# Forgetting attention with its logits formed in both orders: one for the row maximum, one for the exponentials

### Which function is being tuned?

```python
def _forgetting_attention(q, k, v, f_pre, g_q, g_k):
    ...
    qh = _rmsnorm(heads(q), g_q)
    kh = _rmsnorm(heads(k), g_k)
    vh = heads(v)
    c = jnp.cumsum(jax.nn.log_sigmoid(f_pre.astype(jnp.float32)), axis=1).transpose(0, 2, 1)
    scale = F_HEAD_DIM ** -0.5
    for start in range(0, L, Q_BLOCK):
        end = min(start + Q_BLOCK, L)
        logits = jnp.einsum('bhtd,bhsd->bhts', qh[:, :, start:end], kh[:, :, :end]).astype(jnp.float32) * scale
        logits = logits + c[:, :, start:end, None] - c[:, :, None, :end]
        mask = np.arange(start, end)[:, None] >= np.arange(end)[None, :]
        logits = jnp.where(mask, logits, -jnp.inf)
        p = jax.nn.softmax(logits, axis=-1).astype(vh.dtype)
        outs.append(jnp.einsum('bhts,bhsd->bhtd', p, vh[:, :, :end]))
    ...
```

### What was edited?

Logits are formed twice. With tokens on partitions (`row`), VectorE adds the forget term and takes the maximum in one instruction that writes back to PSUM; these logits are used for nothing else. The maxima of two heads are turned into rows and spread over all partitions by a matmul (`turn`, `spread`). With keys on partitions (`score`), VectorE adds the key's forget sum and the spread, negated maximum (`shift`), ScalarE exponentiates, and the result is the weights operand of the product with the values as it is. A column of ones behind the values of each head gives the sum of the exponentials. GpSimd makes the masked copies for the diagonal blocks. Queries and keys are now both scaled over the whole width in the mLSTM stage by `HeadUnits`: squares, sums over heads on 16 rows, root, one reciprocal, a spread by matmul and 16 products. There the mLSTM keeps 1 bank for its cast row (2 before) and 3 for its scores (4 before). The transposes of the exponentials, their copies, `stage_head_scale`, `KeyScale` and the eight idle matmuls (`WARM`) are gone. `stage_mixer_in` turns the forget sums into columns (`ccol`) too. `OUT_STEPS` places the nine steps of the mLSTM's output norm at heads instead of units.

In the diff, cut to its core, removed lines of the attention stage are left out (they stand in the listing above).

```diff
--- before.py
+++ after.py
...
             nc.vector.tensor_copy(acol[0:META, 0, :], turn_ps[0:META, 0:4])
             nc.vector.tensor_copy(emcol[:, :, :], turn_ps[:, 32:48].rearrange("p (j h) -> p j h", h=4))
+            nc.vector.tensor_copy(ccol[:, 1:, :], turn_ps[:, 64 + HF:64 + 5 * HF].rearrange("p (j h) -> p j h", h=HF))
+            nc.vector.tensor_copy(ccol[0:META, 0, :], turn_ps[0:META, 64:64 + HF])
...
+    TILES = [n for pair in range(HF // 2) for n in (4 + pair, pair)]
+    UNITS = [(n, half) for n in TILES for half in range(2)]
...
+    def square(self, act, n):
+        if n >= 4:
+            act.wait_ge(self.summed, n - 3)
+        self.nc.scalar.activation(self.sq[:, n % 4, :], self.qk[:, n, :], ACT.Square).then_inc(self.squared, 1)
+    def total(self, pe, n):
+        pe.wait_ge(self.squared, n + 1)
+        at = C_HEADS + HB - 2 - self.first_row(n)
+        for half in range(2):
+            last = self.nc.tensor.matmul(self.ps[half][0:2 * HF, 0:HALF2], self.core.e[:, at:at + 2 * HF], self.sq[:, n % 4, half * HALF2:(half + 1) * HALF2],
+                                         start=n == 0, stop=n == HF - 1)
+        last.then_inc(self.summed, 1)
+    def root(self, act):
+        act.wait_ge(self.summed, HF)
+        for half in range(2):
+            self.nc.scalar.activation(self.rt[:, half, :], self.ps[half][0:2 * HF, 0:HALF2], ACT.Sqrt, bias=self.core.eps[0:2 * HF, 1:2]).then_inc(self.rooted, 1)
+    def gains(self, dve):
+        v, pairs = self.core.v, self.core.c[0:2 * HF, C_IDENT:C_IDENT + 2 * HF]
+        self.nc.vector.tensor_copy(self.pick[:, :, :, :], pairs.rearrange("p (n two) -> p n two", two=2).unsqueeze(3).to_broadcast([2 * HF, HF, 2, DF]))
+        self.nc.vector.scalar_tensor_tensor(self.g[:, :], v[:, V_FQK:V_FQK + 1], 8.0, v[:, V_FQK + 1:V_FQK + 2], ALU.mult, ALU.mult).then_inc(self.gained, 1)
+    def invert(self, dve):
+        dve.wait_ge(self.rooted, 2)
+        self.nc.vector.reciprocal(self.rt[:, :, :], self.rt[:, :, :]).then_inc(self.inverted, 1)
+    def spread(self, pe, u):
+        n, half = self.UNITS[u]
+        row = self.first_row(n)
+        if u == 0:
+            pe.wait_ge(self.inverted, 1)
+        if u >= 2:
+            pe.wait_ge(self.scaled, u - 1)
+        rows = self.pick[:, row // 2, :, :].rearrange("p two d -> p (two d)")
+        self.nc.tensor.matmul(self.ps[u % 2][:, 0:HALF2], rows, self.rt[:, half, :], start=True, stop=True).then_inc(self.cast, 1)
+    def scale(self, dve, u):
+        n, half = self.UNITS[u]
+        if u == 0:
+            dve.wait_ge(self.gained, 1)
+        dve.wait_ge(self.cast, u + 1)
+        part, by = self.part(n, half), self.ps[u % 2][:, 0:HALF2]
+        if n >= 4:
+            self.nc.vector.scalar_tensor_tensor(part, part, self.g[:, 0:1], by, ALU.mult, ALU.mult).then_inc(self.scaled, 1)
+        else:
+            self.nc.vector.tensor_tensor(part, part, by, ALU.mult).then_inc(self.scaled, 1)
...
@@ -2166,9 +2204,10 @@
     rows_landed = nc.alloc_semaphore("ml_rows_landed")
     with core.stage() as ctx:
         ew = sb(nc, ctx, "ml_ew", [P, 2, o])
-        pm = banks(nc, ctx, "ml_pm", 2)
-        psc = banks(nc, ctx, "ml_ps", 4)
+        pm = banks(nc, ctx, "ml_pm", 1)[0]
+        psc = banks(nc, ctx, "ml_ps", 3)
         po = banks(nc, ctx, "ml_po", 2)
+        units = HeadUnits(nc, core, ctx, fqk)
         block = core.open_block(ctx)
         @block.sync
...
+            def scores(h):
+                if h:
+                    pe.wait_ge(shifted, N * h)
+                nc.tensor.matmul(pm[:, :], core.r[0:HM, R_SEL + h * P:R_SEL + (h + 1) * P], mrow[:, META:], start=True, stop=True).then_inc(cast, 1)
                 for j, (rows, c, t0) in enumerate(S_TILES):
                     u = h * N + j
-                    if u >= 4:
-                        pe.wait_ge(weighted, u - 3)
-                    nc.tensor.matmul(psc[u % 4][0:rows, 0:T - t0], qk[:, HM + h, c:c + rows], qk[:, h, META + t0:T2], start=True, stop=True).then_inc(scored, 1)
+                    if u >= 3:
+                        pe.wait_ge(weighted, u - 2)
+                    nc.tensor.matmul(psc[u % 3][0:rows, 0:T - t0], qk[:, HM + h, c:c + rows], qk[:, h, META + t0:T2], start=True, stop=True).then_inc(scored, 1)
+            def mix(h):
                 for i in range(TT):
                     u = h * TT + i
                     if u >= 2:
@@ -2198,32 +2239,81 @@
                         last = nc.tensor.matmul(po[u % 2][:, 0:DM + 1], e(h, j, i * P - t0, P), v[0:rows, j, h, :], start=(j == 0), stop=(j == i + 1))
                     last.then_inc(mixed, 1)
+            scores(0)
+            for n in range(4):
+                units.total(pe, n)
+            mix(0)
+            for n in range(4, HF):
+                units.total(pe, n)
+            scores(1)
+            mix(1)
+            scores(2)
+            for u in range(0, 4):
+                units.spread(pe, u)
+            mix(2)
+            for u in range(4, 8):
+                units.spread(pe, u)
+            scores(3)
+            for u in range(8, 12):
+                units.spread(pe, u)
+            mix(3)
+            for u in range(12, 16):
+                units.spread(pe, u)
         @block.vector
...
+            def weigh(h):
                 for j, (rows, c, t0) in enumerate(S_TILES):
                     u = h * N + j
                     dve.wait_ge(scored, u + 1)
                     dve.wait_ge(expd, u + 1)
                     if j:
                         dve.wait_ge(masked, h * TT + j)
-                    nc.vector.scalar_tensor_tensor(e(h, j), psc[u % 4][0:rows, 0:T - t0], DM ** -0.5, e(h, j), ALU.mult, ALU.mult).then_inc(weighted, 1)
+                    nc.vector.scalar_tensor_tensor(e(h, j), psc[u % 3][0:rows, 0:T - t0], DM ** -0.5, e(h, j), ALU.mult, ALU.mult).then_inc(weighted, 1)
+            units.gains(dve)
+            for h in range(HM):
+                shift(h)
+                weigh(h)
+                if h == 1:
+                    units.invert(dve)
+                for u in range(8 * (h - 2), 8 * (h - 1)) if h >= 2 else ():
+                    units.scale(dve, u)
...
+            units.square(act, 2)
+            units.square(act, 3)
+            take(0)
+            for n in range(4, HF):
+                units.square(act, n)
+            exp(1)
+            units.root(act)
+            take(1)
+            for h in range(2, HM):
+                exp(h)
+                take(h)
...
-def stage_forgetting_attention(nc, core, qk, v, rq, negc, y, beside):
+MAIN = META + P * (TT - 1)
+ROW_UNITS = [[(h, i, part) for i, parts in ((0, (0,)), (1, (0,)), (2, (0,)), (3, (1, 2))) for part in parts for h in (2 * pair, 2 * pair + 1)]
...
+def stage_forgetting_attention(nc, core, qk, v, negc, ccol, tables, y, beside):
...
+        negd = sb(nc, ctx, "fa_negd", [P, HF, T])
...
+        def beside_rows(h):
+            if h not in ROWS_BESIDE:
+                return []
+            pair, a, b = ROWS_BESIDE[h]
+            return [10 * pair + n for n in range(a, b)]
+        def portion(rows, j):
+            return rows[len(rows) * j // N:len(rows) * (j + 1) // N]
...
+            def mask_cast(h):
+                if h == 0:
+                    pool.wait_ge(up_loaded, 16)
+                pool.wait_ge(cast_copied, h + 1)
+                if h >= 2:
+                    pool.wait_ge(shifted, N * (h - 1))
+                nc.gpsimd.tensor_tensor(bd[:, h % 2, :].rearrange("p (i t) -> p i t", i=TT), bm[:, h % 2, :].rearrange("p (i t) -> p i t", i=TT),
+                                        negup[:, :].unsqueeze(1).to_broadcast([P, TT, P]), ALU.add).then_inc(cast_masked, 1)
+            def mask_diagonal(h):
+                nc.gpsimd.tensor_tensor(negd[:, h, :].rearrange("p (i t) -> p i t", i=TT), negc[:, h, META:].rearrange("p (i t) -> p i t", i=TT),
+                                        core.e[:, C_NEGDIAG:C_NEGDIAG + P].unsqueeze(1).to_broadcast([P, TT, P]), ALU.add).then_inc(diagonal, 1)
+            for h in range(4):
+                mask_diagonal(h)
+            for h in range(HF):
+                mask_cast(h)
+                if h < 4:
+                    mask_diagonal(4 + h)
+                if h == 4:
+                    out.root(pool)
         @block.tensor
...
+            def row(n):
+                h, i, part = order[n]
+                if n >= 3:
+                    pe.wait_ge(row_read, n - 2)
+                a, b = ((0, META + P * (i + 1)), (0, MAIN), (MAIN, T2))[part]
+                nc.tensor.matmul(rb[n % 3][:, 0:b - a], qk[half(h), h // 2, META + i * P:META + (i + 1) * P], qk[half(h), 4 + h // 2, a:b],
+                                 start=True, stop=True).then_inc(row_ready, 1)
+            def turn(pair):
+                pe.wait_ge(topped, pair + 1)
+                if pair:
+                    pe.wait_ge(cast_copied, 2 * pair)
+                for i in range(TT):
```

(163 more changed lines are left out.)

221 lines of the change are left out of this document (65 added, 156 removed).

### Where does the old version spend its time?

The page is one execution under the profiler, slowest core; times in us unless marked ns, Lnnn a source line. Parts: engine busy times, 40 slices in busy tenths (PEclk is TensorE's granted clock), DMA queues, the critical chain, the costliest instruction groups (busy, mean ns, idle before and its releaser), DMA issues. The chain is left out here.

```text
span 3143.4 us, 31729 instructions
## 1 busy us (share of the span) xinstructions
PE 2513.9 (80%) x10649; PEld 1759.3 (56%) x10649; DVE 1811.6 (58%) x3538; ACT 976.6 (31%) x2413; POOL 1153.0 (37%) x1001
## 2 busy tenths in 40 slices
PE   6998998898999888999998799976001337999995
PEld 5667888776867777986676544432001235444442
DVE  5664333543212841613562779887877779555555
ACT  4532333223122532423322233332003777111111
POOL 0003233432422123000002266655666643555554
PEclk9999998999998989899658899988555558999998
DMA  3221000222322012221002699998999875999998
GB/s 124 81 68 41 14 14 16 81 82 68 107 70 91 1 41 68 82 81 55 4 1 87 244 363 360 328 354 323 349 375 367 333 287 192 405 402 396 397 398 316
DMA packets 215791, 586.63 MB, mean 187 GB/s; under 512 B 21968, under 2 KB 75632, under 8 KB 215376
## 3 DMA queue, kind: packets, MB, share of 16 engines
q0 software_dynamic: 110592, 402.70, 34.1%
q1 hardware_dynamic: 105040, 181.94, 16.7%
HBM read 582.38 MB, written 2.20 MB: 186 GB/s over the span
## 5 line engine op out<-in xcount | busy, mean ns | idle before, releaser
L2902 POOL DMA_INDIRECT expert_weights<-in_peer_u,expert_ids x384 | 371.6, 968 | 207.2 <-issue 108.1
L3187 PE MATMUL ex_lone<-expert_weights,ex_diag 128*128 128x512 f32 x512 | 246.7, 636 | 65.1 <-ACT ex_diag L3059 47.2
L2962 DVE CUSTOM_DVE_ANT_0 expert_weights<-expert_weights,ex_lone 128x1024 f32<-128x1024 f32 x244 | 282.3, 1217 | 25.2 <-issue 25.2
L3217 PE MATMUL qu_qp<-weights_raw,expert_weights 128*128 128x512 f32 x512 | 244.9, 600 | 7.4 <-DMA weights_raw<-in_peer_v 6.3
L3217 PE MATMUL qu_sp<-weights_raw,expert_weights 128*128 128x512 f32 x512 | 240.6, 592 | 0.0
L3048 ACT ACTIVATE ex_small<-expert_dots 128x1 f32<-128x1 f32 x256 | 51.1, 200 | 558.8 <-DVE expert_dots L2962 496.2
L3187 PEld LDWEIGHTS ex_lone<-expert_weights,ex_diag 128*128 128x128 f32 x512 | 102.2, 204 | 198.7 <-issue 194.8
L2902 POOL DMA_INDIRECT expert_weights<-in_peer_v,expert_ids x128 | 125.6, 981 | 138.4 <-PE ex_lone L3187 74.0
L3217 PEld LDWEIGHTS qu_qp<-weights_raw,expert_weights 128*128 128x128 f32 x512 | 92.1, 189 | 142.8 <-issue 74.9
L3217 PEld LDWEIGHTS qu_sp<-weights_raw,expert_weights 128*128 128x128 f32 x512 | 97.3, 190 | 122.5 <-issue 122.5
L2962 DVE CUSTOM_DVE_ANT_0 expert_weights<-expert_weights,ex_build 128x1024 f32<-128x1024 f32 x122 | 142.0, 1217 | 32.0 <-ACT ex_build L3112 14.2
(11 more groups left out here) (541 smaller groups left out, 6642.0 us busy)
## 6 DMA issues: line engine op xcount, KB each, us to landing
weights_raw<-in_peer_v SPq DMA_DIRECT2D x128, 512.0 KB
weights_raw<-in_a_w_in SPq DMA_DIRECT2D x24, 1024.0 KB
weights_raw<-in_b_w_in SPq DMA_DIRECT2D x16, 1024.0 KB
weights_raw<-in_w_in SPq DMA_DIRECT2D x14, 1024.0 KB
weights_raw<-in_peer_query SPq DMA_DIRECT2D x11, 1024.0 KB
weights_raw<-in_a_w_out SPq DMA_DIRECT2D x8, 1024.0 KB
weights_raw<-in_b_w_out SPq DMA_DIRECT2D x8, 1024.0 KB
expert_weights<-in_peer_u,expert_ids POOLq DMA_INDIRECT x384
```

The lines of the kernel that those rows point to most:

```text
L2902: nc.gpsimd.indirect_dma_start(out=row, out_offset=None, in_=table, in_offset=bass.IndirectOffsetOnAxis(ap=ids[:, tile, s:s + 1], axis=0)) ...
L2962: nc.vector.tensor_tensor_reduce(u, u, row, 1.0, 0.0, ALU.mult, ALU.add, dot[:, tile % 2, s:s + 1]).then_inc(dotted, 1)
L3187: last = nc.tensor.matmul(acc[FIRST][half][:, :], diag[:, s % DIAGS, :], v_row(FIRST, s)[:, half * 512:(half + 1) * 512], start=False, sto ...
L3217: last = nc.tensor.matmul(acc[tile][half][:, :], w_t[:, k, b, :], v_block(b)[:, half * 512:(half + 1) * 512], start=False, stop=b == BLOCK ...
```

### How fast was the old version?

| | before |
|---|---|
| time, median of 3 runs | 3032.32 us (3031.31 to 3033.37) |
| span of the profiled execution | 3143.4 us |
| PE, PEld, DVE, ACT, POOL busy over the span | 80%, 56%, 58%, 31%, 37% |
| mLSTM stage | about 1451 to 1498 us |
| forgetting attention | about 1498 to 1656 us |

### What happened to the run time?

Run time stayed within half a per cent, up by 0.48%.

| | before | changed |
|---|---|---|
| time, median of 9 runs | 3031.31 us | 3044.42 us |
| ratio, 95% interval | | 1.0048 (1.0036 to 1.0059) |
| PE, DVE, ACT, POOL busy, us | 2513.9, 1811.6, 976.6, 1153.0 | 2509.0, 1797.9, 963.5, 1168.7 |

The changed kernel is slower by about 13 us. The profiled execution of the kernel before had a span of 3143 us against 3031 us timed, with the excess in the expert stage; that of the changed kernel has 3041.5 us.

A forecast was written before the change was run, and what follows sets the result against it. The prediction took TensorE at the low clock to bound the attention, and TensorE to be nearly full in the mLSTM. Attention -33 us (to about 124 us) and mLSTM +19 us gave -14 us, hence 3018 us, range 2985 to 3055.

The forecast's parts named there:

- That TensorE bounds the attention of the kernel before, at the low clock: Attention before: 32 units take 132 us, with PE 126.3 us busy at a mean clock of 0.52.
- That the wide score blocks bring the clock back in each head, as in the mLSTM: Attention: wide score blocks restore the clock (mLSTM 0.87 on average), so 8 heads take about 13 us each.
- That dropping VectorE's and ScalarE's steps would help: Attention: transposes, their copies and many small VectorE steps with waits go, within a saving of 33 us.
- The opening of the attention, 12 us: Start of the attention: ten row units, turn, cast and mask take 12 us; the opening before takes 25 us.
- The nine steps of the mLSTM's output norm on VectorE, 8 us that nothing covers: Attention: norm steps add 8 us uncovered, beside 12 us of opening and 8 heads of about 13 us.
- The scaling in the mLSTM, 19 us given back: mLSTM stage: sixteen sums and sixteen spreads cost 16 us, roots and last products 2 to 3 us: 19 us.
- The strongest way to the other side: Attention: clock stays at 0.5 as PE waits for VectorE; 180 us, total about 3074 us; chance of slower overall 0.25.

The follow-up runs named there:

- a second trace of the old order: The kernel before with only its table of constants in DRAM 128 columns wider, against the kernel before: ratio 0.9998 (0.9983 to 1.0013), trace span 3028.1 us.

### Why was the prediction wrong?

The change was forecast to save 14 us (3018 us) and cost 13 us (3044.42 us against 3031.31 us, ratio 1.0048 with 1.0036 to 1.0059). The time lies inside the stated range of 2985 to 3055 us, on the other side of the kernel before.

**The cause of the measured outcome.** Scaling queries and keys in the mLSTM stage, where TensorE is already full, costs more than the attention gets back. With that scaling left out of the changed kernel the mLSTM stage took 41.6 us instead of 67.0 us. The attention took 146.4 us instead of 158.7 us in the kernel before. 25.4 us given and 12.3 us taken is a loss of 13 us; a second trace of the old order has 23.5 us given and 11.4 us taken, 12 us. Of the miss of 26 us against the forecast, by that trace, 21.6 us are the attention, which was to save 33 us and saved 11.4, and 4.5 us are the mLSTM, which was to lose 19 us and lost 23.5.

**That TensorE bounds the attention of the kernel before, at the low clock: right, and it bounds the changed one too.** In the changed kernel a late head is 7.4 us of products with the values, 6.5 us of scores and 2.1 us of spread (the matmul that casts the maxima over all partitions), back to back, in a period of 15.6 us, while VectorE is busy for 6 us of it. With ten of the fourteen products of a head left out, 5.1 us a head came off, of the 5.3 us that they cost at 1.2 GHz.

**That the wide score blocks bring the clock back in each head, as in the mLSTM: this step failed.** The forecast put a head at 13 us, eight of them at 104 us. Behind the opening the attention took 134.1 us, 30 us over that; 8 us came back as the norm steps below cost nothing. The granted clock over the whole stage was 0.53. It was 0.50 over the last 64.2 us, with TensorE busy for 61.8 of them, and in one stretch for 16.0 of 16.0 us. A mean clock of 0.87 was carried over from the mLSTM, whose products have 129 columns and whose cast and scores have 512; the attention's products have 65 columns. But the width of the products does not decide it alone: with most of them left out the clock was still 0.53, and with them strewn between the scores it was 0.51 and the attention took 161.2 us. What rule the clock follows here stays open.

**That dropping VectorE's and ScalarE's steps would help: hardly.** VectorE lost 33 us and ScalarE 19 us of work in the attention between the trace of the kernel before and that of the changed one, and behind the opening the time stayed as it was, 133.9 and 134.1 us. For TensorE at the low clock the new order of the logits is hardly cheaper: 15.6 us a head, and 17.3 us in each second head, where maxima are turned, against 16.8 us in the old order. With the scaling moved alone, and the old order and its eight idle matmuls kept, the attention took 142.7 us and the kernel was at a ratio of 1.0028 (1.0006 to 1.0049). The scaling that left the attention accounts for its gain and more, 15 to 16 us; most of that is the opening, and behind it 16.5 us less work on VectorE brought 3.7 us (133.9 to 130.1 us). The idle matmuls took 9.2 us of those 142.7 us, ahead of a transpose that VectorE and ScalarE waited for. The old order without them was not run; by the estimate from that trace the new order of the logits would be 7 to 13 us dearer than it.

**The opening of the attention, 12 us: right.** From the first matmul to the first score with keys on partitions it was 1530.12 - 1517.82 = 12.3 us. The opening before took 24.9 us, 15.8 us of it for the scaling and 7.0 us for the idle matmuls, so all that the attention saved lies here.

**The nine steps of the mLSTM's output norm on VectorE, 8 us that nothing covers: wrong in kind, small.** Steps of 2.28 us on VectorE ran beside 6.45 us of scores on TensorE, which did not pause; they cost nothing in the late heads.

**The scaling in the mLSTM, 19 us given back: right in kind, too small.** The sixteen sums and sixteen spreads were taken as 0.5 us each, 16 us; their passes occupied TensorE for 7.5 + 12.5 = 20.0 us, half of the spreads at the low clock, and the mLSTM's own products took 22.4 us beside them and 19.0 us without, with a granted clock of the stage of 0.81 and 0.96. No cost of the smaller number of PSUM banks shows, as the 41.6 us were measured with it.

**The strongest way to the other side, the clock at 0.5 throughout as TensorE keeps waiting for VectorE, a head of 21 us and 3074 us: the clock came nearly so, the reason and the price did not.** Behind the opening the clock was 0.54 and eight heads took 134.1 us, not 168. TensorE was at 0.50 with hardly a wait. And 21 us is what 2.1 us of spread, 6.5 us of scores, 7.4 us of products and some 5 us of logits for the row maximum add up to one behind the other. In the changed kernel's trace these logits run side by side with the scores where the two read heads on different halves of the partitions: 400 columns of the one and 512 of the other took 1.87 us, as long as the 512 alone. At 0.50, five such logit matmuls added 1.8 us to the scores of a head. With all of these logits left out the clock was 0.50 and the attention only 11.6 us shorter, 7.6 us of it in the opening.

The page "TensorE: Matmul & The Clock Gate" of the Trainium skill says in its section "Why this matters for your kernels" that TensorE kept busy without pause gets to the full clock. The trace does not agree for these float32 products, scores and spreads: 15.8 and 16.0 us busy of 16 us, at 0.50.

### What carries over to other kernels?

Work that leaves a stage is a gain only by its share on the engine that ends that stage, and work that enters another one costs its full time if TensorE is full there, plus what the clock of that stage loses: 20 us of matmuls lengthened the mLSTM by 25 us. Idle matmuls are work too: look at what waits behind them, and compare two orders of a computation with both having them or neither. Where TensorE is the bound and shows 0.5 of its clock, count both orders of a computation in TensorE time at that clock before counting what the other engines save, and don't assume a higher clock for the new order without a stretch of the same mix of shapes that shows it. When two profiles are compared, first look at whether one of their spans fits its timed runs: here a single odd trace would have put half of the loss into a stage that was not concerned.

### What did the runs show of the hardware?

- Float32 matmuls with hardly any idle time (61.8 us busy of 64.2, and 16.00 of 16.00 us within it) ran at a granted clock of 0.50. Where wide logit matmuls were added to such heads the clock was 0.56 to 0.64 in places; removing ten of fourteen narrow products left it at 0.53.
- Two float32 matmuls whose operands lie on different halves of the partitions (0 to 63 and 64 to 127), each writing a PSUM bank of its own, ran side by side when they were issued one behind the other: 400 and 512 columns, two passes each, in 1.87 us at the low clock, what the 512 columns took alone.
- The order matters: the same matmuls took 146.4 us with narrow products in one piece and 161.2 us with them placed between the wide blocks. About 8 us of the difference arise at one and the same clock (16.7 against 15.6 us a head at 0.50), the rest goes with the clock (0.53 and 0.51).
- A pass with 65 columns took 7.40 us / 28 = 264 ns at the low clock. The products of the old order with 64 columns cost the same: 2.58 us for 10 passes.
